# Feed-forward products of high weights against high and low x as one matmul of 512 columns

## The edit

x high and x low now lie in one tensor, so that one matmul can read both as 512 columns. The product of the high weights goes to a whole bank: high x in columns 0 to 255, low x in columns 256 to 511; low weights by high x are added to the first half. VectorE adds the two halves with a reduction (strided, 512 elements in, 256 out). In the first feed-forward relu moves from ScalarE into VectorE's squaring. In the second, silu reads the summed gate from SBUF, and ups are summed into `up_s` before the product. VectorE's sum now stands ahead of its `lo`, and ScalarE's silu waits for it. A few semaphores elsewhere are merged.

```diff
@@ -228,8 +228,8 @@
         wl = sb("wl", [P, UNITS, 1024], F32R)
 
         h = sb("h", [P, NT, D])
-        xTh = sb("xTh", [P, KC, T1], F32R)
-        xTl = sb("xTl", [P, KC, T1], F32R)
+        xT = sb("xT", [P, 2, KC, T1], F32R)
+        xTh, xTl = xT[:, 0, :, :], xT[:, 1, :, :]
         yTh = sb("yTh", [P, KC, S], F32R)
         yTl = sb("yTl", [P, KC, S], F32R)
 
@@ -818,8 +819,6 @@
             def ffn1_hidden(fu, par, n0, stride=0, i=0):
 
                 for j in range(2):
-                    unit_wait(fu + j, stride, i)
-                    act.activation(hid_t[:, j, :], fm[:, j, 0:S], ACT.Relu).then_inc(emptied[j], 1)
                     hi(fu + j + 4, stride, i)
                 for j in range(2):
                     act.wait_ge(hid_s, i * (stride // 2) + (2 * n0 + j + 1))
@@ -1099,10 +1098,8 @@
 
             def silu_gate(fu, stride=0, i=0, k=0):
                 for j in range(2):
-                    unit_wait(fu + j, stride, i)
-                    if k > 0:
-                        act.wait_ge(swi_m, i * (stride // 3) + 2 * (k - 1) + j + 1)
-                    act.activation(gate_s[:, j, :], fm[:, j, 0:S], ACT.Silu).then_inc(swi_a, 1)
+                    act.wait_ge(gate_sum, i * (stride // 3) + 2 * k + j + 1)
+                    act.activation(gate_s[:, j, :], gate_s[:, j, :], ACT.Silu).then_inc(swi_a, 1)
                     hi(fu + j + 4, stride, i)
 
             def hid2_hi(fu, stride=0, i=0, k=0, out=hid2_h):
@@ -1391,13 +1388,22 @@
             for n in range(24, 26):
                 lo(n)
 
+            def unit_wait(pu, stride=0, i=0):
+                dve.wait_ge(unit_done, i * stride + (pu + 1))
+
+            def halves_sum(out, bank):
+
+                return dve.tensor_reduce(out, bank.rearrange("p (a n) -> p n a", a=2), AX, ALU.add)
+
             def ffn1_hidden(fu, par, n0, stride=0, i=0):
                 for j in range(2):
-                    lo(fu + j + 4, stride, i)
-                    dve.wait_ge(emptied[j], along(AFTER[j], fu + j, stride, i))
+                    unit_wait(fu + j, stride, i)
+                    halves_sum(hid_t[:, j, :], fm[:, j, :]).then_inc(emptied[j], 1)
                     if n0:
                         dve.wait_ge(hid_lo, i * (stride // 2) + 2 * n0 + j - 1)
-                    TT(hid_q[:, j, :], hid_t[:, j, :], hid_t[:, j, :], ALU.mult).then_inc(hid_s, 1)
+                    dve.wait_ge(emptied[j], along(AFTER[j], fu + j, stride, i))
+                    STT(hid_q[:, j, :], hid_t[:, j, :], 0.0, hid_t[:, j, :], ALU.max, ALU.mult).then_inc(hid_s, 1)
+                    lo(fu + j + 4, stride, i)
                 for j in range(2):
                     k = i * (stride // 2) + 2 * n0 + j + 1
                     dve.wait_ge(hid_hi, k)
@@ -1686,8 +1692,12 @@
 
             F2 = 2 * P_FF2
 
-            def gate_units(fu, stride=0, i=0):
+            def gate_units(fu, stride=0, i=0, k=0):
                 for j in range(2):
+                    unit_wait(fu + j, stride, i)
+                    if k > 0:
+                        dve.wait_ge(swi_m, i * (stride // 3) + 2 * (k - 1) + j + 1)
+                    halves_sum(gate_s[:, j, :], fm[:, j, :]).then_inc(gate_sum, 1)
                     lo(fu + j + 4, stride, i)
 
             def hid2_mul(fu, stride=0, i=0, k=0, high_=hid2_h, low_=hid2_l, units=2):
@@ -1697,7 +1707,9 @@
                     dve.wait_ge(unit_done, i * stride + (fu + j + 1))
                     if k:
                         dve.wait_ge(swi_lo, n - 2)
-                    TT(hid2[:, j, :], gate_s[:, j, :], (ma, mb)[j][:, 0:S], ALU.mult).then_inc(swi_m, 1)
+                    halves_sum(up_s[:, j, :], (ma, mb)[j]).then_inc(up_sum, 1)
+                    dve.wait_ge(up_sum, n)
+                    TT(hid2[:, j, :], gate_s[:, j, :], up_s[:, j, :], ALU.mult).then_inc(swi_m, 1)
                     if j < units:
                         lo(fu + j + 4, stride, i)
                 for j in range(2):
@@ -1763,11 +1775,27 @@
                 mm(out, wh_, xl, start=False, stop=False)
                 return mm(out, wl_, xh, start=False, stop=last)
 
+            def halves(bank, wh_, wl_, x, first, last):
+
+                mm(bank.rearrange("p (a n) -> p a n", a=2), wh_, x, start=first, stop=False, skip_group_check=True)
+                return mm(bank[:, 0:S], wl_, x[:, 0, :], start=False, stop=last, skip_group_check=True)
+
             def three_tok(out, xh, xl, wh_, wl_, first, last, group=True):
 
                 mm(out, xh, wh_, start=first, stop=False, skip_group_check=not group)
                 mm(out, xh, wl_, start=False, stop=False, skip_group_check=not group)
                 return mm(out, xl, wh_, start=False, stop=last, skip_group_check=not group)
+
+            def half_steps(pu, stride=0, i=0):
+
+                unit_ready(pu, stride, i)
+                bank_ready(pu % 2, pu, stride, i)
+                a, b = (split_view(w, pu % UNITS, "cols") for w in (wh, wl))
+                for k in range(KC):
+                    last = halves(fm[:, pu % 2, :], a[:, k, :], b[:, k, :], xT[:, :, k, 0:S], k == 0, k == KC - 1)
+                    if k == KC - 1:
+                        last.then_inc(unit_done, 1)
+                    yield
 
             def fm_steps(pu, xh, xl, off, n, col=0, stride=0, i=0):
 
@@ -2015,7 +2043,7 @@
 
             def ffn1_up(fu, stride=0, i=0):
                 for j in range(2):
-                    run(fm_steps(fu + j, xTh, xTl, 0, S, stride=stride, i=i))
+                    run(half_steps(fu + j, stride, i))
 
             def ffn1_down(fu, par, n0, stride=0, i=0, last_=False):
                 pe.wait_ge(hid_lo, i * (stride // 2) + 2 * n0 + 2)
@@ -2291,7 +2319,7 @@
                     for k in range(KC):
                         if need is None and stride == 0 and j == 0 and k % 4 == 0:
                             pe.wait_ge(ut_lo, pieces[0] - 2 + k // 4 * 2)
-                        last = three(banks[j], a[:, k, :], b[:, k, :], xTh[:, k, 0:S], xTl[:, k, 0:S], k == 0, k == KC - 1)
+                        last = halves(banks[j], a[:, k, :], b[:, k, :], xT[:, :, k, 0:S], k == 0, k == KC - 1)
                     last.then_inc(unit_done, 1)
 
             def ffn2_down(fu, k, stride=0, i=0, last_=False):
@@ -2299,22 +2327,22 @@
                 for j in range(2):
                     acc_unit(fu + j, hid2_h[:, j, :], hid2_l[:, j, :], False, last_ and j == 1, stride, i)
 
-            gates, ups = (fm[:, 0, 0:S], fm[:, 1, 0:S]), (ma[:, 0:S], mb[:, 0:S])
+            gates, ups = (fm[:, 0, :], fm[:, 1, :]), (ma, mb)
             pe.wait_ge(emptied[0], EMPTIED0[F2])
-            slice_up(F2, gates, swi_a, None)
+            slice_up(F2, gates, gate_sum, None)
             pe.wait_ge(emptied[1], EMPTIED1[F2])
-            slice_up(F2 + 2, ups, swi_m, None)
+            slice_up(F2 + 2, ups, up_sum, None)
             open_acc()
             for i in rounds(pe, 4):
                 for n in range(2):
-                    slice_up(F2 + 4 + 6 * n, gates, swi_a, 2 * n + 1, 12, i)
+                    slice_up(F2 + 4 + 6 * n, gates, gate_sum, 2 * n + 1, 12, i)
                     ffn2_down(F2 + 6 + 6 * n, n, 12, i)
-                    slice_up(F2 + 8 + 6 * n, ups, swi_m, 2 * n + 1, 12, i)
-            slice_up(F2 + 52, gates, swi_a, 17)
+                    slice_up(F2 + 8 + 6 * n, ups, up_sum, 2 * n + 1, 12, i)
+            slice_up(F2 + 52, gates, gate_sum, 17)
             ffn2_down(F2 + 54, 8)
-            slice_up(F2 + 56, ups, swi_m, 17)
-            slice_up(F2 + 58, gates, swi_a, 19)
-            slice_up(F2 + 60, ups, swi_m, 19)
+            slice_up(F2 + 56, ups, up_sum, 17)
+            slice_up(F2 + 58, gates, gate_sum, 19)
+            slice_up(F2 + 60, ups, up_sum, 19)
             acc_tail(range(F2 + 62, F2 + 66), [(x[:, j, :], l[:, j, :]) for x, l in ((hid2_h, hid2_l), (end_h, end_l)) for j in range(2)],
                      inputs=[(swi_lo, 20), (swi_lo, 20), (swi_lo, 22)],
                      between=lambda: transposes(h, h_ready, 12, range(2), high))
```

More of the change, by code:

```diff
@@ L349, in build @@
         hid2 = carve(c6, 2, S)
+        up_s = carve(c6, 2, S)
         hid2_h = y2[:, 0:2 * S].rearrange("p (j n) -> p j n", j=2)
@@ L397, in build @@
         hid_s, hid_hi, hid_lo = (sem(n) for n in ("hid_square", "hid_hi", "hid_lo"))
-        ab_sb, abT_ps = sem("ab_copied"), sem("ab_rows")
+        ab_sb = sem("ab_copied")
         ab_hi, ab_ps, ab_out, ab_act, g_ready, gc_ps, gc_act, gc_ready = (
             sem(n) for n in ("ab_w_hi", "ab_in_psum", "ab_ready", "ab_act", "g_ready", "gc_in_psum", "gc_exp", "gc_ready"))
-        ab_lo = sem("ab_w_lo")
         rot_out, rope_out, s2_ps, s2_max, s2_exp, s2_p, p2T_ps, p2T_a, p2T_v, o2_ps, o2_hi, o2_lo = (
@@ L413, in build @@
             "inv_p_in_psum", "inv_p_ready", "inv_z_in_psum", "inv_x_ready", "inv_xt_ready"))
+        gate_sum, up_sum = sem("ffn2_gate_summed"), sem("ffn2_up_summed")
```

(20 more changed lines are left out.)

## What the kernel has to compute

```python
# first block, D_FF = 4096
f = rmsnorm(x, g_pre_ffn)
x = x + rmsnorm(square(relu(f @ w_ff1)) @ w_ff2, g_post_ffn)
# second block, D_FF_2 = 2816 (11 tiles of 256)
f = rms_norm(h, ln_pre_ffn)
f = (silu(f @ w_ffn_gate) * (f @ w_ffn_up)) @ w_ffn_down
h = h + rms_norm(f, ln_post_ffn)
```

## Where the time went without the edit

| | |
|---|---|
| time, median of 3 runs | 922.09 us (921.77 to 922.47) |
| span of the profiled execution | 919.7 us |
| TensorE busy | 907.4 us (99%) |
| VectorE busy | 600.9 us (65%) |
| ScalarE busy | 518.5 us (56%) |
| first feed-forward, 116 to 287 us | TensorE 171.00, VectorE 96.93, ScalarE 83.93 us |
| inside the second, 740 to 880 us | TensorE 140.00, VectorE 73.40, ScalarE 61.81 us |
| granted TensorE clock in both | 1.00 of full speed |
| high part of a unit (ScalarE, L627) | 1.05 us |
| low part of a unit (VectorE, L1172) | 1.23 us, the next one 1.14 us after its start |
| relu or silu of 128x256 (ScalarE) | 0.39 us; high copy of the hidden tile 0.42 us |

### Its profile

One profiled execution on the slowest core, in us unless ns is written; L12 is line 12 of the kernel. 1 busy time (PEld: TensorE's weight loads), 2 busy tenths in 40 slices (PEclk: granted clock), 3 DMA queues, 4 the chain that ended last, 5 costly groups with the idle time before them and its releaser, 6 DMA issues.

```text
span 919.7 us, 16900 instructions
## 1 busy us (share of the span) xinstructions
PE 907.4 (99%) x6570; PEld 842.5 (92%) x6570; DVE 600.9 (65%) x959; ACT 518.5 (56%) x905; POOL 24.5 (3%) x36
## 2 busy tenths in 40 slices
PE   9999999999999999999999999999999999999998
PEld 7978899999998999999999999999987999999986
DVE  5598765555556666768787777765758455554576
ACT  6468754444446755557556464745549444444463
POOL 4100300000000000000000000000000000000000
PEclk9999999999999999999999999999999999999999
DMA  9823776666654454553223140415554655566541
GB/s 287 272 68 98 181 194 185 189 193 194 193 183 132 144 184 143 177 158 121 88 89 96 47 137 20 164 44 186 184 195 164 203 183 183 182 188 194 177 172 47
DMA packets 107647, 143.43 MB, mean 156 GB/s; under 512 B 3016, under 2 KB 95432, under 8 KB 107600
## 3 DMA queue, kind: packets, MB, share of 16 engines
q1 hardware_dynamic: 105648, 137.60, 46.8%
q0 software_dynamic: 1744, 4.98, 2.5%
q10 hardware_dynamic: 208, 0.20, 0.1%
HBM read 141.72 MB, written 1.05 MB: 155 GB/s over the span
## 4 chain that ended last, share of the span: by engine, by line
PE 85%; DVE 7%; ACT 5%; issue 2%; DMA 0%; DVEq 0%; ACTq 0%
PE ps L1762 15%; PE ps L1764 15%; PE ps L1763 15%; PE ps L1770 8%; PE ps L1768 8%; PE ps L1769 8%; PE ps L2168 2%; PE ps L2155 2%; PE ps L2172 2%; DVE wl L1172 1%; ACT wh L627 1%; DVE R L1501 1%; PE ps L1951 1%; PE ps L1859 1%; DVE h L1243 1%
## 5 line engine op out<-in xcount | busy, mean ns | idle before, releaser
L1172 DVE TENSOR_TENSOR wl<-w_raw,wh 128x1024 fp32r<-128x1024 f32 x251 | 305.0, 1224 | 213.5 <-ACT wh L627 212.9
L1762 PE MATMUL ps<-xTh,wh 128*128 128x256 f32 (+1 forms) x1160 | 334.8, 289 | 1.1 <-DVE xTl L1198 0.8
L1763 PE MATMUL ps<-xTl,wh 128*128 128x256 f32 (+1 forms) x1160 | 326.2, 281 | 0.0
L1764 PE MATMUL ps<-xTh,wl 128*128 128x256 f32 (+1 forms) x1160 | 326.2, 281 | 0.0
L627 ACT ACTIVATE wh<-w_raw 128x1024 fp32r<-128x1024 f32 x251 | 263.2, 1053 | 81.1 <-PE ps L1770 59.8
L1762 PEld LDWEIGHTS ps<-xTh,wh 128*128 128x128 f32 x1160 | 219.1, 189 | 4.6 <-issue 2.7
L1763 PEld LDWEIGHTS ps<-xTl,wh 128*128 128x128 f32 x1160 | 218.4, 188 | 1.9 <-issue 1.0
L1764 PEld LDWEIGHTS ps<-xTh,wl 128*128 128x128 f32 x1160 | 219.2, 189 | 0.0
L1768 PE MATMUL ps<-wh,y 128*128 128x512 f32 x224 | 87.9, 392 | 0.0
L1770 PE MATMUL ps<-wh,y 128*128 128x512 f32 x224 | 87.6, 391 | 0.0
L1769 PE MATMUL ps<-wl,y 128*128 128x512 f32 x224 | 87.1, 389 | 0.0
(11 more groups left out here) (373 smaller groups left out, 1336.9 us busy)
## 6 DMA issues: line engine op xcount, KB each, us to landing
w_raw<-in_w_in_dram SPq DMA_DIRECT2D x42, 1024.0 KB, 5.2
w_raw<-in_w_ff_dram SPq DMA_DIRECT2D x32, 1024.0 KB, 5.5
w_raw<-in_w_ffn_gate_dram SPq DMA_DIRECT2D x11, 1024.0 KB, 5.3
w_raw<-in_w_ffn_up_dram SPq DMA_DIRECT2D x11, 1024.0 KB, 5.3
w_raw<-in_w_ffn_down_dram SPq DMA_DIRECT2D x11, 1024.0 KB, 5.0
w_raw<-in_w_out_dram SPq DMA_DIRECT2D x8, 1024.0 KB, 5.1
w_raw<-in_w_proj_a_dram SPq DMA_DIRECT2D x4, 1024.0 KB, 5.1
w_raw<-in_w_proj_b_dram SPq DMA_DIRECT2D x4, 1024.0 KB, 5.2
```

What stands on the lines that cost most here:

```text
L1172: TT(low_part, raw_unit(SLOT[p], j, layout), high_part.bitcast(F32), ALU.subtract).then_inc(w_lo, 1)
L1762: mm(out, wh_, xh, start=first, stop=False)
L1763: mm(out, wh_, xl, start=False, stop=False)
L1764: return mm(out, wl_, xh, start=False, stop=last)
```

## Forecast, written ahead of the run

TensorE was taken to bound the first feed-forward, the VectorE and ScalarE chain the second: 922.1 - 2.4 (first feed-forward) + 2.7 (slices) + 0.5 (start) + 5 (end) = 927.9 us, put at 927.5, range 920.5 to 933.

## Measured

The edit cost 0.92% of the run time.

The changed kernel took 929.92 us (median of 4 runs, 929.44 to 930.6), before it 921.93 us: ratio 1.0092, 95% interval 1.0079 to 1.0105, that is 8.0 us slower. The span of the profiled execution went from 919.7 to 927.6 us, by 7.9 us.

What follows compares the result with a forecast made beforehand.

Steps and rivals of the forecast that it cites:

- Main cause: Second feed-forward: VectorE and ScalarE hand work over in fixed order, 17.0 us a slice against TensorE's new 16.5 us.
- The saving of the matmuls: Both feed-forwards: about 0.009 us less TensorE time for each of 608 blocks, 2.4 us in the first and 3.3 us in the second.
- The first feed-forward: VectorE's 7.7 us per four units hides behind TensorE's 11.0 us, so the 2.4 us saving stays.
- The sum's duration: Each of 76 units adds a VectorE sum over 512 PSUM elements; the nearest row, a reduction of 512, took 0.686 us.
- Loss per slice: Second feed-forward: about 0.3 us lost per slice against 16.75 us before, 2.7 us over nine slices.
- The start: Start of the second feed-forward: 0.5 us lost.
- The end: Last ups, gates and ups, without down units between: the chain ends about 5 us later and the last down products wait.
- The strongest way to the other side: Sums are shorter or overlap, second feed-forward slices stay TensorE-bound, the tail loses 2 us: 918.4 us; faster by over 0.2%: 0.15.

## Review

### Why the prediction was right

The change was forecast to cost 5.4 us (927.5 us) and cost 8.0 us (929.9 us). The cause was the one named. Two terms of the sum were off by much, one too large and one too small, so that the total came as near as it did partly by luck.

**Main cause.** In the second feed-forward ScalarE's silu and high copy wait for VectorE's new sum, ScalarE's next high weight part stands behind them, and VectorE's low weight part and its next sum behind that. This serial ring is slower than TensorE. It was shown by moving ScalarE's high weight part ahead of the silu and the high copy, and nothing else: with all sums in place the kernel took 916.8 us instead of 929.9 us, 4.9 us less than the kernel before. With the sums of the second feed-forward left out it took 916.9 us, the same. So the load of these sums on VectorE (47.5 us more busy time in the whole kernel, those of the first feed-forward included) and their reads of PSUM are not the cause.

**Where the 13 us between the two orders lie.** The spans, 927.6 and 915.0 us, differ by 12.6 us. Two waits of TensorE for a hidden tile, ahead of the first down units and of the last, are 2.2 and 4.0 us. The half clock behind them cost 1.7 and 2.4 us. From the second hidden tile to the tenth a slice takes 16.92 us instead of 16.63 us, over eight slices 2.3 us. The sum is 12.6 us. With the order changed in the last two slices alone the kernel took 923.0 us, 7.0 us less than 929.9 us, of which the last wait and the half clock behind it are 6.4 us.

**The saving of the matmuls: right in kind, a little large.** It was put at 0.009 us a block, where the rows of before give 0.010 us (0.355 less 0.345 us). The new block takes 0.349 us against 0.355 us; in the second feed-forward, with the sums left out, a slice bound by TensorE went from 16.83 to 16.62 us for 32 blocks, 0.0066 us a block. For 608 blocks that is 4.0 us, not the forecast 5.7 us. With TensorE in the lead throughout, the kernel gained 4.9 us; where the other 0.9 us come from was not traced.

**The first feed-forward: right.** VectorE's work was said to hide there and 2.4 us to stay. With the change in the first feed-forward alone the kernel took 919.5 us against 921.7 us, 2.2 us less (ratio 0.9972, 0.9959 to 0.9984).

**The sum's duration: right.** 0.686 us was taken from a reduction that reads SBUF, 0.687 us was measured from PSUM with a stride. The Trainium skill ("VectorE: DVE Perf Modes", section "The perf-mode tier table") has tensor_reduce at its basic rate wherever its operands lie. The two durations agree with that.

**Loss per slice: too large.** The ring of VectorE and ScalarE was put at 17.0 us a slice and measured 16.92 us. But the slice before was read from one step of 16.75 us, and such steps alternate with 16.95 us; the mean was 16.83 us. The term was 0.7 us over eight slices, not 2.7 us over nine. Several steps should have been averaged.

**The start: far too small, the step that failed.** The loss there was put at 0.5 us, without a working. The second feed-forward began 2.3 us ahead of before (TensorE's first gate matmul starts at 701.43 instead of 703.73 us), and the second hidden tile came 2.8 us behind (739.35 instead of 736.58 us): 5.1 us.

```profile
736.58 0.75 DVE L1706 TENSOR_TENSOR y<-R,y 128x256 fp32r<-128x256 f32 x2
```

```profile
739.35 0.75 DVE L1718 TENSOR_TENSOR y<-R,y 128x256 fp32r<-128x256 f32 x2
```

Two things were left out. The ring rules already in the first slice: from VectorE's first sum (706.53 us) to the first low part of a hidden tile (720.83 us) it takes 14.30 us, and TensorE, through with its gates and ups, waits 2.2 us for that tile. With the high weight parts moved ahead, the first sum starts as late (706.72 us), but the tile follows after 9.56 us and TensorE doesn't wait; so the late first sum is not the cause. And TensorE, once it had waited 2.2 us, ran at 1.2 GHz, half of its 2.4 GHz, until about 725.3 us.

**The end: about right, for part of its reason.** The loss behind the last ups, gates and ups, which have no down units between them, was put at 5 us; from the tenth hidden tile to the end of the span it took 4.4 us more than before. The late hidden tile was foreseen, the half clock behind the wait was not. The clock fell behind waits of 2.2 and 4.0 us and stayed at 1.00 in the slices between, where TensorE lost about 0.2 us ahead of the down units (0.33 us instead of 0.12 us from one matmul to the next). The Trainium skill ("TensorE: Matmul & The Clock Gate", section "What's actually happening") names the same two levels and ties them to how busy the engine has been. The granted clock of 0.50 behind the waits agrees.

**The same loss cut at TensorE's rows.** A hidden tile can come late without holding up TensorE, so where the stages are cut moves the shares. Cut at TensorE's first gate matmul, at the end of the first down units (727.38 us before, 728.88 us changed) and at the start of the last ups, gates and ups (862.16 and 864.21 us), the start lost 3.80 us, the eight slices 0.55 us and the end 5.85 us. Either way the start was sized far too small and the slices too large.

**The strongest way to the other side** was that the slices stay bound by TensorE and only the end loses, 918.4 us. The ring excluded it in the order given (16.92 us a slice, 16.62 us where TensorE sets the pace); with the high weight parts moved ahead, the kernel ran at 916.8 us.

### What to carry to other kernels

When an engine off the critical path gets a new step, count its work in the order of the program, with every hand-over to the partner engine, and not as busy time: VectorE was at 70%, and still the ring of two engines set the pace. Put work that waits for nothing new (here the next weights' high part) ahead of the step that waits for the partner. And where a change can open a wait of a few us in front of TensorE, add what the clock takes behind it: here 1.7 and 2.4 us for waits of 2.2 and 4.0 us.

### What the hardware showed that was not expected

- Behind a single wait of 2.2 us the granted clock stood at 0.50; matmuls of 512 columns then started 0.43 us apart instead of 0.23 us, for 3.4 us.
- Joining two matmuls of 256 columns into one of 512 saved 0.0066 us of 0.355 us a block, though two starts of 0.1183 us less one of 0.2267 us had promised 0.010 us. Where the rest stays was not tried.
